# Retention and the output projection behind it in one loop, and keys stored as hi over lo rows

## The diff under test

One loop (`*_mix`) of 22 turns replaces the retention loop and pass 3: turn a does the first part of chunk a, the outputs and pooling of chunk a-1, the transposes of chunk a-2 and the 48 projection matmuls of tile a-3, which are laid between the retention's steps in groups of one or two k. The mixed rows are transposed into PSUM and split from there into `a_hi` and `a_lo`; `mixT` is gone. The retention now holds six PSUM banks, one for the transposes of q and k in turn and one for both pooling steps, so pass 3 has one PSUM pair, not two. The weights of pass 4 are loaded and split in the last turns, four chunks in each of turns NT+1 and NT+2, half of the low parts on DVE. The first load of pooling rows waits until all of pass 2 is stored. Keys of pass 4 are stored with high over low rows per head (four transfers per tile, not two) and loaded with all 128 partitions in one transfer per half.

```diff
-    mixT = dram("mixT", (NT, P, KC, P))
...
-    kT1 = [dram(f"kT1_{part}", (AH, P, T)) for part in ("hi", "lo")]
+    kT1 = dram("kT1", (AH, 2, 2, DH, T))
...
+        def y_of(p, j):
+            return y_ps[1 if p == BACK + 1 else j].rearrange("p b n -> p (b n)")
...
-            return c % 2 == 0 if p == 0 else short(p - 1) and p < NP_ - 1
+            return c % 2 == 0 if p in (0, BACK + 2) else short(p - 1) and p < NP_ - 1
...
-                for dst, part in zip(kT1 if q["name"] == "k1" else qT1, (yT_hi, yT_lo)):
+                if q["name"] == "k1":
+                    for x, part in enumerate((yT_hi, yT_lo)):
+                        for m in range(2):
+                            dst = kT1[:, m, x].rearrange("h d (t p) -> t d h p", p=P)[L]
+                            e.dma_start(dst, part.bitcast(F32)[m * DH:(m + 1) * DH]).then_inc(s_yst, 16)
...
+        s_f_plo = sem("s_f_plo")
+        T_bank, sc_ps, o_ps, U_ps, pool_ps, fT_ps = [ps[:, b, :].rearrange("p (h n) -> p h n", n=P)
+                                                      for b in (0, 1, 4, 5, 6, 7)]
+        OUT0 = BACK + 1
+        K1 = OUT0 + 1
+        edges = {0: 1, CT - 1: 2, CT: 1, NT - 1: 2}
+        k1_hi = {NT + 1: range(0, 4), NT + 2: range(4, KC)}
+        def runs(body):
+            for a in range(NT + 4):
+                body(a, a % 2)
+        def tile_args(t):
+            return OUT0, t, t // 2, t % 2, t < 2
...
+        def sp_mix(e):
...
+            sp_stored(e, OUT0)
+            load_pg(e, 0, 0)
             load_back(1, 1)
...
+            load_pg(e, 1, 1)
+            def body(a, j):
+                if has(a, 3, NT + 3):
+                    sp_late(e, *tile_args(a - 3))
+                if has(a, 0, NT):
+                    ge(e, s_f_mixr, a - 1)
+                    e.dma_start(vg_in[:, j, HB:], vg0[a, :, HB:]).then_inc(s_gr_in[j], 16)
+                if has(a, 1, NT - 1):
+                    e.wait_ge(s_f_o, a)
+                    load_v(a + 1, 1 - j)
+                    load_back(a + 1, 1 - j)
+                if has(a, 4, NT + 4):
+                    sp_store(e, OUT0, a - 4, j)
+                if has(a, 1, NT - 1):
+                    e.wait_ge(s_f_dT, a)
+                    e.wait_ge(s_f_g, a)
+                    load_pg(e, a + 1, 1 - j)
                 if has(a, 0, NT - 2):
+                    e.wait_ge(s_f_T, 2 * a + 2)
                     e.wait_ge(s_f_k, a + 1)
                     load_qk(e, a + 2, j)
...
+                if a == NT:
+                    e.wait_ge(s_f_dT, NT)
+                    e.wait_ge(s_f_yp, NT)
+                    e.wait_ge(s_f_g, NT)
+                    for c in range(W_SLOTS):
+                        sp_weights(e, K1, c)
+                if a == NT + 1:
+                    stage_over(e, 2)
+                    sp_x_first(e, K1)
+                    sp_weights(e, K1, W_SLOTS)
+                if a == NT + 2:
+                    for c in range(W_SLOTS + 1, KC):
+                        sp_weights(e, K1, c)
+            runs(body)
...
+        def act_mix(e):
+            def body(a, j):
+                if has(a, 4, NT + 4):
+                    act_main(e, *tile_args(a - 4))
                 if has(a, 0, NT):
                     ge(e, s_f_sc, a)
+                    e.wait_ge(s_f_T, 2 * a + 1)
+                    e.activation(qkT[:, 1], T_bank, ACT.Copy).then_inc(s_f_qkT, 1)
+                if has(a, 2, NT + 2):
+                    e.wait_ge(s_mm, base(OUT0) + a - 1)
+                    e.wait_ge(s_f_pTT, a - 1)
+                    e.activation(a_hi[j][:, RH:, :], fT_ps, ACT.Copy).then_inc(s_f_pTs, 1)
+                if has(a, 1, NT + 1):
+                    ge(e, s_f_yp, a - 1)
+                    e.wait_ge(s_f_dT, a)
+                    e.activation(poolT[:, :, :], pool_ps, ACT.Copy).then_inc(s_f_pT, 1)
+                if has(a, 0, NT):
                     ge(e, s_f_qd, a)
+                    e.wait_ge(s_f_T, 2 * a + 2)
+                    e.activation(qkT[:, 0], T_bank, ACT.Copy).then_inc(s_f_qkT, 1)
+                if has(a, 1, NT + 1):
+                    e.wait_ge(s_f_oc, a)
+                    e.activation(o_sq[:, :, :], o_cent[:, :, :], ACT.Square, scale=P ** -0.5).then_inc(s_f_sq, 1)
                 if has(a, 2, NT + 2):
+                    e.wait_ge(s_f_rTT, a - 1)
+                    e.activation(a_hi[j][:, 0:RH, :], fT_ps, ACT.Copy).then_inc(s_hi, 1)
                 if a == NT + 1:
+                    stage_end(e, 2)
+                for c in k1_hi.get(a, ()):
+                    act_weights(e, K1, c)
+                if a == NT + 1:
+                    act_square(e, K1, 0, 0)
+                    act_norm(e, K1, 0, 0)
+                if a == NT + 2:
+                    act_square(e, K1, 0, 1)
+                    act_hi(e, K1, 0, 0, 0)
+            runs(body)
...
+        def dve_mix(e):
+            e.wait_ge(s_gate, len(GATES))
             e.memset(fwd_state[:, 0], 0.0).then_inc(s_f_S, 1)
...
+            def body(a, j):
                 if has(a, 1, NT):
+                    ge(e, s_f_o, a - 1)
                     e.wait_ge(s_f_S, a)
                     e.wait_ge(s_f_U, a)
                     for h in range(RH):
...
                                                      scalar=c_dec[:, 0, h:h + 1], in1=U_ps[:, h, :],
                                                      op0=ALU.mult, op1=ALU.add)
                     ins.then_inc(s_f_S, 1)
+                if has(a, 4, NT + 4):
+                    dve_main(e, *tile_args(a - 4))
+                if has(a, 2, NT + 2):
+                    e.wait_ge(s_f_pTs, a - 1)
+                    e.tensor_tensor(a_lo[j][:, RH:, :], fT_ps, a_hi[j][:, RH:, :], ALU.subtract).then_inc(s_f_plo, 1)
+                if has(a, 1, NT + 1):
+                    e.wait_ge(s_f_o, a)
+                    e.tensor_reduce(head_sum[:, :], o_ps, AX.X, ALU.add).then_inc(s_f_sum, 1)
+                    e.wait_ge(s_f_sum, 2 * a - 1)
+                    e.tensor_scalar(head_mean[:, :], head_sum[:, :], -1.0 / P, None, ALU.mult).then_inc(s_f_sum, 1)
+                    e.wait_ge(s_f_sum, 2 * a)
+                    e.tensor_tensor(o_cent[:, :, :], o_ps, heads(head_mean[:, :]), ALU.add).then_inc(s_f_oc, 1)
                 if has(a, 0, NT):
+                    e.wait_ge(s_f_qkT, 2 * a + 2)
                     for d in range(2):
                         ins = e.tensor_tensor(qT_dec[:, j, d], qkT[:, 0], q_dec[:, d], ALU.mult)
                     ins.then_inc(s_f_qd, 1)
+                if has(a, 1, NT + 1):
+                    e.wait_ge(s_f_sq, a)
+                    e.tensor_reduce(head_var[:, :], o_sq[:, :, :], AX.X, ALU.add).then_inc(s_f_var, 1)
                 if has(a, 2, NT + 2):
+                    e.wait_ge(s_hi, base(OUT0) + a - 1)
+                    e.tensor_tensor(a_lo[j][:, 0:RH, :], fT_ps, a_hi[j][:, 0:RH, :], ALU.subtract).then_inc(s_split, 1)
+                if a == NT + 1:
+                    stage_end(e, 2)
+                for c in k1_hi.get(a, ()):
+                    if split_on_dve(K1, c):
+                        weights_lo(e, K1, c)
+                if has(a, 1, NT + 1):
+                    e.wait_ge(s_f_rs, a)
+                    e.tensor_tensor(o_norm[:, :, :], o_cent[:, :, :], heads(head_rstd[:, :]), ALU.mult)\
+                        .then_inc(s_f_on, 1)
+                    e.wait_ge(s_gr_in[1 - j], 8 * (a - 1 - (1 - j)) + 16)
+                    ge(e, s_f_rTT, a - 1)
+                    e.wait_ge(s_f_on, a)
+                    e.tensor_tensor(mix[:, 0:RH, :], o_norm[:, :, :],
+                                    vg_in[:, 1 - j, HB:].rearrange("p (h n) -> p h n", n=P), ALU.mult)\
+                        .then_inc(s_f_mixr, 1)
                 if has(a, 0, NT):
                     e.wait_ge(s_f_sc, a + 1)
                     e.tensor_tensor(sc_masked[:, j], sc_ps, decay_mask[:, :, :], ALU.mult).then_inc(s_f_scm, 1)
+                if has(a, 1, NT + 1):
+                    ge(e, s_f_pTT, a - 1)
+                    e.wait_ge(s_f_g, a)
+                    e.wait_ge(s_f_yp, a)
+                    e.tensor_tensor(mix[:, RH:, :], pool_ps, gate_scaled.rearrange("p (h n) -> p h n", n=P), ALU.mult)\
+                        .then_inc(s_f_mixp, 1)
+                if a == NT + 2:
+                    dve_look(e, K1, 0, 0, 0, 0)
+            runs(body)
...
+        def pool_mix(e):
+            def body(a, j):
                 if has(a, 0, NT):
+                    ge(e, s_f_U, a - 1)
                     e.wait_ge(s_qk_in[j], 8 * (a - j) + 16)
                     e.tensor_tensor(k_scaled[:, j], qk_in[j][:, HB:].rearrange("p (h n) -> p h n", n=P),
                                     heads(k_dec[:, 0, :]), ALU.mult).then_inc(s_f_k, 1)
+                if has(a, 4, NT + 4):
+                    pool_main(e, *tile_args(a - 4))
+                if has(a, 1, NT + 1):
+                    if a == 1:
                         e.wait_ge(s_rc, 96)
```

(181 more changed lines are left out.)

209 lines of the change are left out of this document (34 added, 175 removed).

## The program it belongs to

```python
# layer 0: retention heads and pooling groups behind one input and one output projection
q, k, v, g_r, p, g_p = split(h @ w_in)
o_f, _ = retention_scan(q, k, v, log_g[0], sc_f, False, False)     # chunks of 128 rows, a state runs along them
o_b, _ = retention_scan(q, k, v, log_g[1], sc_b, True, True)
ret  = from_heads(head_layernorm(o_f + o_b)) * silu(g_r)           # 4 heads of 128
pool = pool_mix(p, pool_w, pool_scale) * silu(g_p)                 # 4 groups of 128
y = concatenate([ret, pool]) @ w_out                               # (rows, 1024) @ (1024, 1024)
x = x + gate * rmsnorm(y, norm_post)
# layer 1: differential attention, 8 heads of 2 x 64; keys of all 2304 rows
k = axial_rope(split_qk(norm(x) @ w_k), rows, cols)
```

## The kernel as it stood

| what | before |
|---|---|
| device time, median of 3 runs | 1802.7 us (1793.24 to 1994.96) |
| profiled execution: its time, and the span of its slowest core | 1803.52 us, 1801.7 us |
| PE (TensorE matmul) busy | 1701.6 us (94%) |
| DVE, ACT, POOL busy | 869.1, 550.7, 535.9 us |
| retention and pass 3 lie at | about 695 to 872 us, and 872 to 1073 us |
| a 512 KB weight chunk, issue to landing (median) | 6.2 us |
| key transfers of the attention, issue to landing | 7.9 to 18.8 us, median 12.9 |

### Profiler output for the unedited kernel

How to read it: one execution, slowest core, us unless ns; L and a number is a source line. 1 busy time by engine, 2 the same in 40 slices (tenths; PEclk the granted TensorE clock), 3 DMA queues, 4 the chain that set the end, 5 groups by cost and what they waited for, 6 DMA issues and landing times.

```text
span 1801.7 us, 22186 instructions; the slowest of 8 cores (1767.0 to 1801.7 us)
## 1 busy us (share of the span) xinstructions
PE 1701.6 (94%) x8681; PEld 1422.5 (79%) x8681; DVE 869.1 (48%) x1300; ACT 550.7 (31%) x843; POOL 535.9 (30%) x471
## 2 busy tenths in 40 slices
PE   6899999999999997988999999899999999788897
PEld 1688888888788887988888888788888888577785
DVE  0655554665323325778422235556522225468872
ACT  1422322111242112223222233333311112367772
POOL 0433331111021113233244443233311111156653
PEclk9999999999999998989999999999999999899999
DMA  8566657778577659879444535666653335787841
GB/s 276 160 160 167 172 164 212 219 213 220 135 194 179 175 159 251 228 216 273 152 164 170 174 135 174 175 185 185 183 164 117 118 115 165 183 193 182 208 123 49
DMA packets 171544, 319.34 MB, mean 177 GB/s; under 512 B 13872, under 2 KB 91824, under 8 KB 170416
## 3 DMA queue, kind: packets, MB, share of 16 engines
q1 hardware_dynamic: 170864, 315.83, 62.8%
q0 software_dynamic: 576, 2.10, 0.4%
HBM read 214.59 MB, written 103.28 MB: 176 GB/s over the span
## 4 chain that ended last, share of the span: by engine, by line
PE 72%; DMA 13%; DVE 6%; SPq 3%; issue 2%; ACT 2%; POOL 1%; DVEq 0%; ACTq 0%; POOLq 0%
PE ps L1394 60%; DMA x_in_s<-x 4%; DMA k_st<-kT_lo 4%; DMA vg_in<-vg 3%; PE ps L574 1%; SPq L1859 1%; PE ps L1369 1%; PE ps L2020 1%; PE ps L2021 1%; PE ps L1992 1%; PE ps L1759 1%; PE ps L2033 1%; PE ps L813 1%; ACT yT_hi L1178 1%; PE ps L1771 1%
## 5 line engine op out<-in xcount | busy, mean ns | idle before, releaser
L1394 PE MATMUL ps<-whi,a_hi 128*128 128x512 f32 x1824 | 571.5, 395 | 8.6 <-DVE a_lo L1250 6.3
L1394 PE MATMUL ps<-wlo,a_hi 128*128 128x512 f32 x1824 | 563.0, 390 | 0.0
L1394 PE MATMUL ps<-whi,a_lo 128*128 128x512 f32 x1824 | 562.7, 390 | 0.0
L1394 PEld LDWEIGHTS ps<-wlo,a_hi 128*128 128x128 f32 x1824 | 343.0, 188 | 72.3
L1394 PEld LDWEIGHTS ps<-whi,a_lo 128*128 128x128 f32 x1824 | 342.9, 188 | 72.0
L1394 PEld LDWEIGHTS ps<-whi,a_hi 128*128 128x128 f32 x1824 | 337.0, 188 | 77.2 <-DVE a_lo L1250 5.8
L1150 ACT ACTIVATE a_hi<-a_raw 128x1024 fp32r<-128x1024 f32 x114 | 120.4, 1056 | 395.3 <-DVE a_raw L1243 211.1
L1039 POOL TENSOR_TENSOR wlo<-w_raw,whi 128x1024 fp32r<-128x1024 f32 x48 | 118.1, 2461 | 333.4 <-ACT whi L1046 333.4
L1250 DVE TENSOR_TENSOR a_lo<-a_raw,a_hi 128x1024 fp32r<-128x1024 f32 x114 | 169.4, 1486 | 89.4 <-ACT a_hi L1150 89.2
L1279 DVE COPY y_out<-ps 128x512 f32<-128x512 f32 (+1 forms) x54 | 46.9, 869 | 297.9 <-ACT y_out L1163 160.7
L1066 POOL TENSOR_TENSOR y_out<-t_cos,t_sin 128x1024 f32<-128x1024 f32 x38 | 95.0, 2499 | 206.9 <-DVE t_sin L1271 206.9
(11 more groups left out here) (183 smaller groups left out, 1844.2 us busy)
## 6 DMA issues: line engine op xcount, KB each, us to landing
a_raw<-hT SPq DMA_DIRECT2D x54, 512.0 KB, 6.4
x_in_s<-in_x_all SPq DMA_DIRECT2D x36, 512.0 KB, 6.1
hT<-a_raw SPq DMA_DIRECT2D x36, 512.0 KB, 3.9
w_raw<-in_od_w_in SPq DMA_DIRECT2D x32, 512.0 KB, 6.2
w_raw<-in_ev_w_in SPq DMA_DIRECT2D x20, 512.0 KB, 7.0
qk<-y_out SPq DMA_DIRECT2D x18, 512.0 KB, 5.8
vg<-y_out SPq DMA_DIRECT2D x18, 512.0 KB, 4.1
pg<-y_out SPq DMA_DIRECT2D x18, 512.0 KB, 4.8
```

The lines of the kernel that those rows point to most:

```text
L1394: mm = e.matmul(y_ps[j][:, b, :], a[:, k, :], w[:, k, b * HB:(b + 1) * HB], start=(k == 0 and a is a_hi[j] and w is hi), stop=(k == KC - 1 ...
```

## Measured

Run time went up by 2.0%.

The changed kernel took 1842.97 us (median of 4 executions, 1818.55 to 1985.54), the kernel before 1850.42 us in the same set (1793.24 to 1994.96). In some executions of either kernel one die runs at a lower clock and takes some per cent longer; without those, 1818.55, 1841.94 and 1844.0 us stand against 1793.24 and 1802.7 us, and the ratio is 1.0203 with a 95% interval of 1.011 to 1.0295. The change made the kernel slower, by 1 to 3%; whether by more than 2% stays open.

The account below looks back on a forecast made before the run. The prediction took the retention to be bound by transfers and its own chain, pass 3 by TensorE. It summed -26 (loop) - 7 (key loads) + 15 (loop's end) = -18 us, giving 1783 us, range 1755 to 1815.

Parts of the forecast that it names:

- 26 us gained in the loop: Merged retention and pass 3: projection matmuls fill PE's waits and mixed-row traffic goes, giving back 26 us.
- 7 in the key loads: Attention: loading keys into all partitions saves some 7 of the 16.0 us that PE waits for them.
- 15 lost in the loop's tail: End of the loop: pass 4's weight splits in line with the last tiles' post-processing, and late loads, idle PE 15 us.
- The loop's gain: Merged retention and pass 3: 26 us given back, against 15 us of PE idle at the loop's end.
- The steady part: Loop's middle turns: PE has projection work during load waits; at full clock up to 32 us could come back.
- 6 us were set aside: Loop's start: 26 counted of up to 32 us, for three turns without projection work and a later first pooling load.
- The single PSUM pair: Merged loop: post-processing delayed 3 us in each of 18 turns costs 54 us, about 1838 us; over 2% slower: 0.10.

Follow-up runs that it names:

- the first three experiments: Old key layout in the changed kernel, 1853.8 us; new key layout in the kernel before, 1862.5; pass 4's x load one tile earlier in the changed kernel, 1845.5.

## Looking back

### Why the prediction was wrong

The forecast was 1783 us: 26 us gained in the loop, 7 in the key loads, 15 lost in the loop's tail, together -18 (from the median of 1802.7 us that makes 1784.7). The change made the kernel about 2% slower; in the profiled executions the mean span of the cores grew by 39.6 us. Of the 57.6 us between the two, 35.8 lie in pass 4, 20.9 in the loop, 8.4 in pass 5 and 2.2 in the rest; the attention gave back 9.6.

- **Main cause, and the step that failed: the key stores of pass 4, which the sum put at nothing.** The prediction counted the new key layout only where keys are read. Written, it needs four transfers of 64 partitions per tile instead of two of 128. In one turn of each kernel's trace these took the issuing engine (SyncE) 3.59 us instead of 0.95. That engine issues the load of a later tile's rows behind them; on ScalarE the square sum of those rows stands ahead of the key copy; and the next stores wait for that copy. This is a ring. On the slowest core its turn took 13.47 us before (mean of 13), little more than the 12.7 us that PE needs for a tile, and 15.34 us after. Pass 4 went from 231.1 to 266.9 us (mean of the cores). With only the old layout put back it took 231.1 us; with only the new layout in the old kernel 257.9; with all four stores kept and just the load of the rows issued one tile earlier 230.5. So it is the order on the issuer, not the bytes. Against the attention's gain of 16.6 us the key layout costs 19 us net by these means, about twice the loop's 9.9.
- **The clock of 0.81 does not explain it.** Six of the eight cores ran part of the changed kernel at a granted clock of 0.81. Cores 2 and 3 did not, and were still 24.0 us slower (1805.2 for 1781.2 us, means): 29.3 from pass 4, 12.6 from the loop, -17.8 from the attention. There the key layout costs 11.5 us net, about as much as the loop. Pass 5 took 8.4 us more in the mean of all cores; on cores 2 and 3 it took 197.9 us, 1.2 more.
- **The key loads** were right in kind and too small: -7 forecast; the attention took 198.1 us for 214.7, -16.6. PE's wait for keys went from 16.0 to 2.4 us.
- **The loop's gain** was forecast at -26 +15 = -11 and came out at +9.9 (383.1 to 393.0 us). The steady part did what was claimed: PE busy 291.5 of 291.5 us at full clock. Both ends were mis-sized. For the first turns 6 us were set aside (32 less 26). In fact the three turns without projection work take long: the second to fourth start at 689.5, 703.5 and 717.7 us on the slowest core, 14 us apart, where the retention before took about 10 us a chunk (182/18). The first projection matmul comes 45.1 us after pass 2's last with PE busy 31.3 us at clock 0.85: about 18 us lost (45.1 - 0.85 x 31.3). PE idles 13.8 of the 45.1 us, 6.8 in two waits for `mix` from VectorE; no run changed these turns, so their cause is read from the trace and not tested. The tail lost about 25 us by the same reckoning (56.1 - 0.87 x 35.65), where 15 were forecast; the mechanism was the one named, post-processing in line with pass 4's weight splits and their late loads. With the loop's end reordered so that the post-processing of tile 16 (the last but one) goes first, the loop took 386.8 us.
- **The single PSUM pair**, named as the way to a slower kernel, did not cost where it was feared: tiles started every 19.2 to 19.3 us in the steady part, with no wait for it. At the loop's end it did: PE waited 14.8 us in two pieces for the last tiles' post-processing, part of the tail's 25.

### What to carry to other kernels

A layout that makes loads cheaper is paid where it is written: count the transfers there and the time their issue takes on the engine that issues them, and see what that engine issues next. A pass that looks full of matmuls can have a ring beside it (load, copy, store, next load) that turns about as fast; what is added to such a ring is lost in every tile, here 1.87 us in each of 18, and putting the load ahead of the store took the loss out. When two loops are merged with a lag, the lag's first and last turns have only one loop's work, and what used to be prepared in the shadow of the second loop moves into them.

### What was not expected of the hardware

The issue of a transfer from SBUF took longer for half the partitions: two stores of 64 partitions took 1.25 us (high part) and 2.34 us (low part) on the issuing engine, the one store of 128 partitions 0.37 and 0.58 us. Over pass 4 one such half store took 0.62 us (high) and 1.18 us (low) in the median. Why is open; no run changed the stores' shape alone. The Trainium skill, page "DMA: Bandwidth & Descriptors", section "Rules for kernel authors", advises one transfer of 128 partitions instead of two to partition halves, because the two share the transfer engines and serialize. The trace agrees with the advice, by those numbers of issue time; the page's reason is not tested here. The same page, section "Issuing engines are not separate DMA queues", calls the time to initiate a transfer usually small relative to the transfer; here four issues were 3.6 us, beside a median of 3.8 and 4.3 us from issue to landing of such stores, and decided pass 4.

The granted clock of 0.81, neither 1.2 nor 2.4 GHz (0.5 and 1.00), lasted 162 us on cores 6 and 7 of the changed kernel, from 1313 us on, PE being busy nearly all of it; just before, on core 7, PE had waited in pass 4 and run 6.8 us at 0.50 and 3.3 us at 1.00. Cores 0, 1, 4 and 5 had such stretches too; cores 2 and 3 had none, nor had any core in the profile of the kernel before. The window of it on core 7 of the changed kernel:

```profile
1312.00:1474.00 162.00, 161.42 (x636) 134.30 (x635) 41.60 (x42) 23.86 (x24) 21.99 (x10) 0.81 0.53 127
```

Whether the change itself makes it likelier stays open: the changed kernel with its tail reordered had none in its profile, and in the set of the first three experiments kernels with either retention had it from passes 0 to 2 on.
